# A gated delta rule on eight cores: the systems of all four token tiles ahead of the state updates

## What was changed

All four tiles of a head are solved first, merged into one list, and the four state updates follow one after another. For that there are four sets of tiles instead of two; five of a set's names now share another's buffer, and the record of dependencies maps them. Each set has one PSUM bank, cut into slots of 128 columns, where a set had two whole banks in turn; dependencies go by bank, and a read counts as a write of it. The transposed, decayed keys (`kdec`) are made at the start of `tile_state`, through bank pa1, into one buffer instead of two. The ring of weight buffers goes from three to two, the ring of 512-column temporaries from three to two.

```diff
         ins = Ins(eng, fn)
+        reads = [self.alias.get(k, k) for k in reads]
+        writes = [self.alias.get(k, k) for k in writes]
         writes = list(writes) + [k for k in reads if k in self.PSUM_KEYS and k not in writes]
...
-    NWS = 3
+    NWS = 2
     wsl = [sb("wsl%d" % i, [128, KT, 128], WDT) for i in range(NWS)]
...
-    t512 = [sb("t512_%d" % i, [128, max(TB, 512)]) for i in range(3)]
-    for i in range(3):
+    t512 = [sb("t512_%d" % i, [128, max(TB, 512)]) for i in range(2)]
+    for i in range(2):
         memset("pool", t512[i][:], 0.0, ["t512_%d" % i])
...
     def tmp512():
-        t5_i[0] = (t5_i[0] + 1) % 3
+        t5_i[0] = (t5_i[0] + 1) % 2
         return t512[t5_i[0]], "t512_%d" % t5_i[0]
...
-    tls = [{n: sb(n + ("" if n in shared_t else "0"), [128, 128]) for n in names}]
-    tls.append({n: (tls[0][n] if n in shared_t else sb(n + "1", [128, 128])) for n in names})
+    NSET = 4
+    own = ["eg", "bb", "qG", "kgT", "dd", "dmC", "dmS", "A0", "A1", "AT1", "PT", "kgtok", "vtok"]
+    ali = {"decT": "dd", "attnT": "dmC", "LTp": "dmS", "AT0": "dmS", "Wn": "kgT"}
+    shared_tl = {n: sb(n, [128, 128]) for n in shared_t}
+    tls = []
+    for si in range(NSET):
+        d = {n: sb("%s%d" % (n, si), [128, 128]) for n in own}
+        for k_, v_ in ali.items():
+            d[k_] = d[v_]
+            P.alias["%s%d" % (k_, si)] = "%s%d" % (v_, si)
+        d.update(shared_tl)
+        tls.append(d)
     tl = tls[0]
-    nbi = [0, 0]
-    kdec2s = [sb("kdec2_%d" % i, [128, 2, 128]) for i in range(2)]
+    kdec2 = sb("kdec2", [128, 2, 128])
...
-                kdecv, kdk = (kdec16, "kdec16") if is_sample else (kdec2s[sid][:], "kdec2_%d" % sid)
+                kdecv, kdk = (kdec16, "kdec16") if is_sample else (kdec2[:], "kdec2")
+                PB, PBK = PR[sid], "pr%d" % sid
+
+                def slot(i, n=1):
+                    return PB[:, i * 128:(i + n) * 128]
...
-                def nb():
-                    nbi[sid] ^= 1
-                    j = 2 * sid + nbi[sid]
-                    return PR[j], "pr%d" % j
...
-                pa_, pak = nb()
+                pa_, pak = slot(0, 2), PBK
...
-                pb_, pbk = nb()
+                pb_, pbk = slot(2, 2), PBK
                 mm(pb_[:, 0:256], knqs[:, tt_, 0:128], knqs[:, tt_, :], True, True, [KQ], [pbk])
...
-                pc_, pck = nb()
+                pc_, pck = slot(0), PBK
...
-                    p1, p1k = nb()
+                    p1, p1k = slot(0), PBK
                     mm(p1[:, 0:128], AT[:], A[:], True, True, [Ak, ATk], [p1k])
                     if kk < nd:
-                        p2, p2k = nb()
+                        p2, p2k = slot(1), PBK
                         mm(p2[:, 0:128], A[:], AT[:], True, True, [Ak, ATk], [p2k])
                     cp("act", An[:], p1[:, 0:128], [p1k], [Ank])
                     if kk < nd:
                         cp("dve", ATn[:], p2[:, 0:128], [p2k], [ATnk])
-                    p3, p3k = nb()
+                    p3, p3k = slot(2), PBK
                     mm(p3[:, 0:128], An[:], tl["PT"][:], True, True, [Ank, ("PT" + SS)], [p3k])
                     tt("dve", tl["PT"][:], tl["PT"][:], p3[:, 0:128], ALU.add, [("PT" + SS), p3k], [("PT" + SS)])
...
-                p1, p1k = nb()
+                p1, p1k = slot(0), PBK
...
-                p2, p2k = nb()
+                p2, p2k = slot(1), PBK
...
-                p3, p3k = nb()
+                p4, p4k = slot(2), PBK
+                mm(p4[:, 0:128], tl["kgtok"][:], tl["PT"][:], True, True, [("kgtok" + SS), ("PT" + SS)], [p4k])
+                act(tl["Wn"][:], p4[:, 0:128], AF.Identity, [p4k], [("Wn" + SS)], scale=-1.0)
+
+            def tile_state(h, tt_, sid):
+                hb = h % 2
...
+                p3, p3k = PA[1], "pa1"
                 P.op("pe", lambda e, p3=p3, tt_=tt_: e.transpose(out=p3[:, 0:128], in_=knqs[:, tt_, 0:128], identity=ident[:]),
                      [KQ, "ident"], [p3k])
...
-                p4, p4k = nb()
-                mm(p4[:, 0:128], tl["kgtok"][:], tl["PT"][:], True, True, [("kgtok" + SS), ("PT" + SS)], [p4k])
-                act(tl["Wn"][:], p4[:, 0:128], AF.Identity, [p4k], [("Wn" + SS)], scale=-1.0)
-
-            def tile_state(h, tt_, sid):
...
-                S_ = [rec2(tile_solve, h, t, t % 2) for t in range(nt)]
-                Q_ = [rec2(tile_state, h, t, t % 2) for t in range(nt)]
-                if nt == 1:
-                    t_ops = S_[0] + Q_[0]
-                else:
-                    t_ops = merge2(S_[0], S_[1]) + Q_[0]
-                    for t in range(1, nt):
-                        t_ops += merge2(Q_[t], S_[t + 1]) if t + 1 < nt else Q_[t]
+                S_ = [rec2(tile_solve, h, t, t) for t in range(nt)]
+                Q_ = [rec2(tile_state, h, t, t) for t in range(nt)]
+                t_ops = []
+                for t in range(nt):
+                    t_ops = merge2(t_ops, S_[t]) if t_ops else list(S_[t])
+                for t in range(nt):
+                    t_ops = t_ops + Q_[t]
```

More of the change, by code:

```diff
@@ L38, in __init__ @@
         self.rec = None
+        self.alias = {}
     PSUM_KEYS = frozenset(["pa0", "pa1", "ps2", "ps3", "pr0", "pr1", "pr2", "pr3"])
@@ L428, in build @@
     e2t = sb("e2t", [128, NTB, H])
-    e2m = sb("e2m", [128, NTB, 16, H])
+    e2mf = sb("e2m", [128, max(NTB * 2, 16) * H])
     gtmp = sb("gtmp", [128, H2])
@@ L482, in do_block @@
         MK = [grp.key]
+        e2m = e2mf[:, 0:nt * nseg * H].rearrange("p (t i h) -> p t i h", t=nt, i=nseg)
         xT = xTf[:, 0:KT * ntok].rearrange("p (k t) -> p k t", k=KT)
@@ L749, in tile_solve @@
                 cp("dve", tl["vtok"][:], p2[:, 0:128], [p2k], [("vtok" + SS)])
-                p3, p3k = nb()
+                p4, p4k = slot(2), PBK
[3 more added lines that the diff above has]
+                hb = h % 2
+                qkva, knqs, zs = qkvas[hb], knqss[hb], zss[hb]
+                QK, KQ, ZK = "qkva%d" % hb, "knqs%d" % hb, "zs%d" % hb
+                tl, SS = tls[sid], str(sid)
+                kdecv, kdk = (kdec16, "kdec16") if is_sample else (kdec2[:], "kdec2")
+                tsl = slice(tt_ * 128, (tt_ + 1) * 128)
+                p3, p3k = PA[1], "pa1"
                 P.op("pe", lambda e, p3=p3, tt_=tt_: e.transpose(out=p3[:, 0:128], in_=knqs[:, tt_, 0:128], identity=ident[:]),
```

## The computation

```python
kk = jnp.einsum('nbhtd,nbhsd->nbhts', k, k)
L = jnp.where(strict, beta[..., :, None] * kk * decay, 0.0)
a_mat = jnp.eye(C, dtype=jnp.float32) + L                 # C = 64 tokens in a chunk
rhs = jnp.concatenate([beta[..., None] * v, (beta * jnp.exp(gc))[..., None] * k], axis=-1)
sol = lax.linalg.triangular_solve(a_mat, rhs, left_side=True, lower=True)
Uv, W = sol[..., :dv], sol[..., dv:]
...
def step(S, xs):                                          # one chunk after another
    Uv_n, W_n, attn_n, qG_n, kdec_n, gt_n = xs
    U = Uv_n - jnp.einsum('bhck,bhkv->bhcv', W_n, S)
    o = jnp.einsum('bhck,bhkv->bhcv', qG_n, S) + jnp.einsum('bhcs,bhsv->bhcv', attn_n, U)
    S = gt_n[..., None, None] * S + jnp.einsum('bhck,bhcv->bhkv', kdec_n, U)
    return S, o
```

## Baseline

| | before |
|---|---|
| time, median of 3 runs | 14131.96 us (14124.68 to 14143.85) |
| the profiled execution | 14131.07 us, its span 14129.5 us |
| TensorE matmul (PE) busy | 7616.7 us, 54% |
| VectorE (DVE) busy | 5430.8 us, 38% |
| ScalarE (ACT) busy | 2985.4 us, 21% |
| granted TensorE clock, cores 0 to 3, cores 4 to 7 | 0.684, 0.691 |
| chain that ended last | PE 35%, DVE 20%, DMA 19%, issue 15%, ACT 9% |

### Profiler output for the unedited kernel

One profiled execution on the slowest core, in us unless ns is written; L12 is line 12 of the kernel. 1 busy time (PEld: TensorE's weight loads), 2 busy tenths in 40 slices (PEclk: granted clock), 3 DMA queues, 4 the chain that ended last, 5 costly groups with the idle time before them and its releaser, 6 DMA issues.

```text
span 14129.5 us, 121818 instructions; the slowest of 8 cores (14064.0 to 14129.5 us)
## 1 busy us (share of the span) xinstructions
PE 7616.7 (54%) x32727; PEld 4979.5 (35%) x32727; DVE 5430.8 (38%) x11921; ACT 2985.4 (21%) x7122; POOL 1555.7 (11%) x2337
## 2 busy tenths in 40 slices
PE   1255555556455645564556555655556556554453
PEld 0133333333333333332334233423333334343343
DVE  0134433443344434442445344524443444323223
ACT  0122222222222222222222122222221222211111
POOL 2101010101011101110111111101001101101101
PEclk9866676667667766676666766667667666655555
DMA  9722242224222422252222422242225222544637
GB/s 96 70 21 21 20 45 23 21 20 63 23 20 21 45 23 20 21 45 39 21 23 26 39 20 21 24 60 22 23 21 47 23 21 20 67 60 61 73 52 83
DMA packets 1777448, 517.74 MB, mean 37 GB/s; under 512 B 1707939, under 2 KB 1764229, under 8 KB 1772421
## 3 DMA queue, kind: packets, MB, share of 16 engines
q0 software_dynamic: 1704864, 428.53, 32.8%
q1 hardware_dynamic: 71926, 81.42, 1.8%
HBM read 897.27 MB, written 41.08 MB: 66 GB/s over the span
## 4 chain that ended last, share of the span: by engine, by line
PE 35%; DVE 20%; DMA 19%; issue 15%; ACT 9%; POOL 1%; DVEq 1%; ACTq 0%; POOLq 0%; SPq 0%
PE pa L211 20%; DMA wsl<-w_in 11%; PE pr L211 7%; DVE cv L228 7%; PE ps L211 5%; DMA wsl<-w_out 3%; DMA wsl<-w_ada 3%; DVE t L240 2%; ACT L216 2%; DVE qkva L228 2%; ACT t L217 1%; DVE xTf L228 1%; DVE UT L225 1%; PE pa L796 1%; ACT qkva L216 1%
## 5 line engine op out<-in xcount | busy, mean ns | idle before, releaser
L211 PE MATMUL pa<-hT,wsl 128*128 128x512 bf16 (+1 forms) x8960 | 2947.2, 432 | 1739.7 <-DMA wsl<-w_in 1508.1
L211 PEld LDWEIGHTS pa<-hT,wsl 128*128 128x128 bf16 x8960 | 1084.4, 129 | 2293.2 <-issue 2044.1
L228 DVE SCALAR_TENSOR_TENSOR cv<-ubuf,wdw,cv 128x512 f32<-128x512 f32 (+1 forms) x2400 | 1608.6, 670 | 143.5 <-DVE cv L228 1.8
L233 ACT COPY A<-pr 128x128 f32<-128x128 f32 x1584 | 410.4, 267 | 3315.0 <-PE pr L211 2676.7
L240 DVE RECIPROCAL t<-t 128x512 f32<-128x512 f32 (+1 forms) x240 | 689.5, 2873 | 761.3 <-ACT t L217 755.7
L225 DVE TENSOR_TENSOR PT<-PT,pr 128x128 f32<-128x128 f32 x1312 | 364.5, 285 | 1335.3 <-PE pr L211 1326.6
L211 PE MATMUL pr<-PT,A 128*128 128x128 f32 x2624 | 679.3, 361 | 186.5 <-ACT A L233 94.5
L211 PE MATMUL pr<-A,AT 128*128 128x128 f32 x2080 | 553.0, 372 | 406.8 <-DVE AT L234 289.1
L216 ACT ACT_TABLE_LOAD x482 | 618.4, 1283 | 645.8 <-PE pr L211 264.3
L225 POOL TENSOR_TENSOR dmC<-decT,pMcT 128x128 f32<-128x128 f32 x256 | 131.5, 522 | 5517.6 <-ACT decT L216 5517.6
L211 PEld LDWEIGHTS pr<-PT,A 128*128 128x128 f32 x2624 | 570.1, 255 | 405.1 <-issue 348.9
(11 more groups left out here) (230 smaller groups left out, 11889.0 us busy)
## 6 DMA issues: line engine op xcount, KB each, us to landing
wsl<-w_in POOLq DMA_DIRECT2D x560, 512.0 KB, 6.4
wsl<-w_out POOLq DMA_DIRECT2D x160, 512.0 KB, 9.2
wsl<-w_ada POOLq DMA_DIRECT2D x96, 512.0 KB, 12.7
xio<-xp SPq DMA_DIRECT2D x16, 1024.0 KB
yp<-xio SPq DMA_DIRECT2D x16, 1024.0 KB
oSs<-xTf SPq DMA_DIRECT2D x16, 1024.0 KB, 8.5
st<-sg SPq DMA_DIRECT2D x16, 240.0 KB, 3.5
ogs<-st SPq DMA_DIRECT2D x16, 240.0 KB, 6.5
```

Of the source, the lines that this page charges most:

```text
L211: return P.op("pe", lambda e: e.matmul(out, lhsT=lhsT, rhs=rhs, start=start, stop=stop, skip_group_check=skip), r, w)
L228: return P.op("dve", lambda e: e.scalar_tensor_tensor(out=out, in0=in0, scalar=scalar, in1=in1, op0=op0, op1=op1), r, w)
L233: return P.op("act", lambda e: e.copy(out=out, in_=in_), r, w)
```

## A guess before measuring

It took order, not a full engine, to pace a prompt head: projection slices requested one after another, with TensorE's queue behind each transfer. 14132 - 60 (heads) + 220 (weight buffers) gave about 14290 us, range 13800 to 14560.

## Measured

Slower: a run takes 1.7% more time than it did.

The changed kernel took 14375.3 us (median of 8 runs, 14368.14 to 14391.42) against 14135.53 for the kernel before beside it: ratio 1.0171, 95% interval [1.0159, 1.0182], 240 us slower. The profiled execution took 14374.31 us.

What follows compares the result with a forecast made beforehand.

Steps and rivals of the forecast that it cites:

- The weight ring's term, +220 us: Output projection: two buffers give 6.1 to 7.0 us a slice against 4.7, 1.4 us or more on some 20 slices, eight blocks.
- a cycle of two slices in the output projection: Output projection with two weight buffers: 12.2 us if a transfer falls to 6.3, up to 14.0.
- The prompt heads' term, -60 us: 64 prompt heads: 5 us gained in the middle, an estimated 4 us lost at the end of each.
- the head's middle: Middle of a prompt head, where engines wait most: four solves covering each other's waits shorten it by 5 us.
- the serial states at the end: Prompt head's end: four state updates in a row among the convolution's instructions, VectorE already busy, an estimated 4 us back.
- One PSUM bank for a solve: Within a solve, one bank makes the two copies and the update serial, which the other tiles cover; no separate size given.

## Afterwards

### Why the prediction was right, and where its terms were not

**The outcome and its cause.** The forecast was slower, 14290 us in a range of 13800 to 14560; 14375.3 us were measured. The main cause is the one that it named: two weight buffers instead of three, through which the 512 KB weight slices are streamed. With that alone the old kernel went from 14125 to 14527 us (ratio 1.0292 [1.0275, 1.0309]), and the changed kernel with three buffers took 13977 us, 1.0% faster than the old one (0.9897 [0.9875, 0.9919]). The new order of solves and states, with the banks and sets that belong to it, is a gain of about 150 us; the memory that it took from the ring cost 400.

**The weight ring's term, +220 us.** The mechanism was right, the size too small: 402 us by itself. The forecast worked with 12.2 to 14.0 us for a cycle of two slices in the output projection, and priced the sum at the lower end, 1.4 us more a slice, for some 20 of the 24 slices of the gate stage and the projection. (Its own terms, 5.3 of matmuls, 6.3 of transfer and 0.8 of hand-over, give 12.4.) The cycle came out at 13.4 to 13.8 us, and a slice at 6.8 us in place of 4.8 (108 against 77 us for sixteen). A transfer, 7.9 us in the rows that the forecast worked with, fell to between 6.5 and 7.3 us, nearly as far as assumed. What it lacked is the second effect: with a buffer less TensorE stands idle for about 4 us after every second slice, where most waits before were 0.5 to 3 us, and the granted clock in the stage fell from 0.96 to 0.75 of 2.4 GHz. The sixteen matmuls of a slice right behind such a wait took 6.1 us (median of eight projections; the clock was 0.58 in one of them) and those of the next slice 3.6 (at 1.00); before, most took 3.6, some 4.4 or 5.3. The longer matmuls hold the buffer longer and so delay the next transfer. The Trainium skill, "TensorE: Matmul & The Clock Gate", section "HAM oscillation — how this bites in real kernels", tells of a matmul loop that falls back to the lower clock at each tile because it waits for its transfer. The trace agrees, with a fall at every second slice: 0.58 behind the wait, 1.00 in the slice after that.

The gate stage ahead of the projection, the convolution's gate with eight slices, went from 33 to 42 us in each prompt layer block, so projection and gate stage lost 41 us together where the forecast had 28. And the sample block, left out of the sum, lost 62 us to the smaller ring alone, the start of the program 12.

**The prompt heads' term, -60 us.** Its signs were right in both parts, and both were too small. The forecast gave the head's middle 5 us and took 4 back for the serial states at the end. In one head of each trace the middle, from the silu of z to the sigmoid of the convolution's gate, went from 42.9 to 34.7 us, and the stretch behind it, in which the convolution now shares VectorE with four serial states, from 41.2 to 47.7. What was overlooked is the front of the head, another 5 us (69.5 to 64.4). In sum a head went from 153.6 to about 147 us, and the prompt heads gained 235 us, not 60.

Part of that gain was in the profile and not in the forecast: activation table loads. Before, the exponentials of a head's solves came in three groups between silu, sigmoid and square root, with eight loads of 1.28 us a head; with all four solves at the start there are five. With three loads a head put back, the kernel took 14520 us, 145 more, 0.76 us for each load of 1.28. At that price the 176 loads that went are an estimated 130 of the 235 us. The Trainium skill, "ScalarE: Activation LUTs", section "Table sets: the hidden batching unit", advises to batch activations by set; that run shows what the new order gained by it. The Trainium skill, "ScalarE: Activation LUTs", section "What ACT_TABLE_LOAD costs", gives 1283 ns for the load, as measured here, and with a drain about 2.66 us for every switch. The measurement decides: in the traces before and after, a load starts as little as 17 ns behind the activation ahead of it, and the next activation 11 ns behind the load (median), so no drain is seen, and a switch cost 0.76 us of the total on average. With the three loads put back the middle stayed at 35.0 us, so its 8 us are not of the loads.

Nor are they all of solving four abreast, as the forecast had it. In a kernel with the old order, two banks in turn for a solve, two weight buffers, four sets of tiles and the keys' copies moved into the state, the middle was at 38.1 us already and the stretch behind it at 44.0 (medians of 48 heads; 42.8 and 41.6 before, 42.7 and 41.6 with two weight buffers alone). About half of the shift from the middle to the end thus comes with the sets, the moved copies or the shorter ring of temporaries, which no run tells apart. From there to the changed kernel, with the new order and one bank, the middle lost 3.4 us, the stretch behind it gained 3.8 and the front lost 5.2 (69.8 to 64.6). How much of that is waits that four tiles cover for each other is not shown.

**One PSUM bank for a solve.** The forecast said that the copies and the update of a solve become serial and that the other tiles cover it. The runs fit this, and show how much depends on it. In the old order, with two solves abreast at most, the changed kernel took 15104 us with one bank for a solve and 14534 with two in turn, so there the one bank costs 570 us, 7 us in most heads. Four abreast with one bank took 147 us a head. What four abreast with two banks would take is not known: the kernel already uses all eight banks.

**The sample block's solves.** The sample block solves one tile alone, so no other solve covers the serial steps: a sample head went from 77.5 to 81 us with the change, stayed at 77.5 with two weight buffers alone and was at 78 when each step of its solve had a bank of its own. That is some 50 us over sixteen heads that the forecast did not see. This is read from traces; the total of the run with own banks, 14351 us, cannot be told from the change's.

**What was right by luck.** The sum missed by only 85 us because two errors had opposite signs: the heads gained some 175 us more than forecast, the ring lost some 180 more, and the sample solves' 50 us were missing.

**What stays open.** The last head of a layer, which has the convolution but no projections of a next head beside it, went from 92 to 101 us with the change, and to 98 with more table loads in it. Serial states with little to hide under may be the reason, or the one bank: in the old order the last head took 111 us with one bank and 95 with two. No run tells these apart in the new order.

### What to carry to other kernels

When a reorder needs memory, price what the memory is taken from in the stage where that works hardest, by its own cycle in the chain of waits: here a 1% gain was paid with a 2.9% loss, most of it in stages that the reorder doesn't touch. Where a ring of n buffers sets the pace, a slice takes (transfer + use + hand-over) / n, the hand-over being the short times between the two: here 14.0 / 3 with three buffers and 13.7 / 2 with two. Price n - 1 buffers by the same sum, and with a longer use, because TensorE slowed down here when it began to wait. One bank for a chain of dependent steps was cheap here only while enough other chains ran beside it: look for the place where the kernel runs it alone.

### What the runs showed of the hardware

Three effects were not expected at their size. The granted clock of the projection fell from 0.96 to 0.75 when, with two weight buffers, waits of about 4 us stood behind every 32 matmuls (before, most were 0.5 to 3 us): the sixteen matmuls right behind a wait took 6.1 us as a median, the next sixteen 3.6, and in one such pair the clock was 0.58 and 1.00. That cost 16 us of matmul time in a layer block (60 to 77 us). The landing of the same 512 KB transfer in the projection fell from 9.2 to 6.7 us as a median when at most two instead of three could be in flight, at a DMA share of 0.82 instead of 1.21 and 77 GB/s instead of 105. And a table load of 1.28 us cost 0.76 us of the total on average in a kernel in which ScalarE is busy for 19% of the span.
